# A decoder block on 8 cores: five weight slots instead of four, with keys and masked scores in shared buffers

## The diff under test

The stream passes through five slots. The room comes from two buffers: the turned keys (`KTr`) go into the two buffers of h and x1 (`hx`), and the masked scores (`Am`) get one buffer instead of two. The places where SyncE issues the turns, the stores of y and the loads of x move by one block, since a load now waits for block i - 5. The first casting load is issued before anything else on GpSimd. In the end tile, VectorE's order of gate sum, product and last sum changes, and ScalarE's square of a part follows its own tanh.

```diff
-NSLOT = 4
+NSLOT = 5
-    KTr = [sb("KTr%d" % i, [128, D], BF16) for i in range(2)]
-    Am = [sb("Am%d" % i, [128, 8, 128], BF16) for i in range(2)]
+    Am = sb("Am", [128, 8, 128], BF16)
...
-                    m = pe.matmul(..., KTr[c % 2][:, sl], VT[:, c, sl],
+                    m = pe.matmul(..., hx[c % 2][:, sl], VT[:, c, sl],
...
         def mask(g, c):
             for hf in range(2):
                 b = full(("sc", g, c, hf))
+                if hf == 0 and 4 * g + c > 0:
+                    full(("o", g if c > 0 else g - 1, (c - 1) % NB, 1))
...
             if not new:                       # VectorE, end tile
-                last_gate(g - 1, 0)
-                last_gate(g - 1, 1)
-                last_product(g - 1, 0)
-                for tb in range(1, NB):
-                    if tb + 1 < NB:
-                        last_gate(g - 1, tb + 1)
-                    last_product(g - 1, tb)
-                    if tb + 1 < NB:
-                        last_sum(g - 1, tb - 1)
-                last_sum(g - 1, NB - 2)
+                for tb in range(NB):
+                    last_gate(g - 1, tb)
+                    last_product(g - 1, tb)
+                    if tb > 0:
+                        last_sum(g - 1, tb - 1)
...
+        cast_load(0)                          # GpSimd, start
         pool.wait_ge(s_cD, 3)
         first_x_rsqrt(0)
-        pool.wait_ge(d_x[0][2], 16)
-        cast_load(0)
+        first_x_rsqrt(1)
         cast_load(1)
-        first_x_rsqrt(1)
         first_x_rsqrt(2)
         first_x_rsqrt(3)
         for i in range(2, NSLOT):
             cast_load(i)
...
         def turn_k(g, c):                     # SyncE
             if by_dma(g):
                 sp.wait_ge(s_KF, 4 * g + 4)
-                if c >= 2:
+                if c < 2:
+                    sp.wait_ge(d_x1T[c + 2], n_dma_x1(g - 1))
+                else:
                     b, n = fill[("kv", g, c - 2, 1)]
                     sp.wait_ge(s_full[b], n)
-                sp.dma_start_transpose(out=KTr[c % 2]...
+                sp.dma_start_transpose(out=hx[c % 2]...
...
         sp.dma_start(out=X[0][:, 0, :], in_=x_d[0:128, :]).then_inc(d_x[0][0], 16)
+        sp.dma_start(out=gpre_b[:, :], in_=gpre_d).then_inc(d_a, 16)
         sp.dma_start(out=ident[:, :], in_=ident_d).then_inc(d_a, 16)
-        sp.dma_start(out=gpre_b[:, :], in_=gpre_d).then_inc(d_a, 16)
...
-                    if k == 10:
+                    if k == 11:
                         turn_k(g, 0)
                         turn_k(g, 1)
-                    if k == 15:
+                    if k == 16:
                         turn_k(g, 2)
```

More of the change, by code:

```diff
@@ L361, in kv @@
                     sl = slice((hf * 4 + jj) * 128, (hf * 4 + jj + 1) * 128)
-                    m = pe.matmul(PB[b][:, jj * 128:(jj + 1) * 128], KTr[c % 2][:, sl], VT[:, c, sl],
+                    m = pe.matmul(PB[b][:, jj * 128:(jj + 1) * 128], hx[c % 2][:, sl], VT[:, c, sl],
                                   start=True, stop=True)
@@ L377, in outputs @@
                     o = PB[b][:, jj * 128:(jj + 1) * 128]
-                    m = pe.matmul(o, Am[c % 2][:, j, :], VT[:, c, sl], start=True, stop=not carried)
+                    m = pe.matmul(o, Am[:, j, :], VT[:, c, sl], start=True, stop=not carried)
                     if carried:
@@ L583, in ev_k @@
             b = full(("KT", g, c))
-            act.copy(out=KTr[c % 2][:, :], in_=TB(b)).then_inc(s_evac[b], 1)
+            act.copy(out=hx[c % 2][:, :], in_=TB(b)).then_inc(s_evac[b], 1)
         def logf(g, j):
@@ L641, in state_copy, with gate_tanh, eg_square @@
                 act.copy(out=Sbf[c % 2][:, :], in_=Sst[:, :]).then_inc(s_sbf, 1)
+        def gate_tanh(g, tb):
+            for half in range(2):
+                evac_done(("WG", g, tb, half))
+                gt = tmp[half][:, :] if g + 1 < NT else gate(tb, half)
+                act.activation(out=gt, in_=gt, func=AF.Tanh, scale=0.5).then_inc(s_gt, 1)
+        def eg_square(g, tb):
+            evac_done(("PL", g, tb, 0))
+            evac_done(("PL", g, tb, 1))
+            if tb == 0:
+                act.wait_ge(s_wosq, 8 * (g + 1))
+            else:
+                act.wait_ge(s_egsq, 4 * g + tb)
+            act.activation(out=junk[:, :], in_=wk[tb % 2][:, :], func=AF.Square,
+                           scale=1.0 / 32.0, accum_out=st_wg(tb, 0)).then_inc(s_egsq, 1)
         def o_square(g, c):
@@ L728, in _ @@
                 ev_x1(g - 1, 1)
-            if old:
+            if old and new:
                 for tb in range(NB + 1):
                     if tb < NB:
[L732 to L736, removed]
+                        gate_tanh(g - 1, tb)
+                    if tb == 0:
                         ev_x1(g - 1, 3)
                         last_decays(g)
-                    if tb == 0 and not new:
+                    if tb > 0:
+                        eg_square(g - 1, tb - 1)
+            if not new:
+                for tb in range(NB):
+                    gate_tanh(g - 1, tb)
+                    if tb == 0:
                         x1_cast(g - 1, 3)
                         ev_x1(g - 1, 2)
-                    if tb == 1 and not new:
+                    if tb == 1:
                         ev_x1(g - 1, 3)
[L744 to L752, removed]
+                    eg_square(g - 1, tb)
             if not new:
@@ L936, in mask @@
                 b = full(("sc", g, c, hf))
-                dve.tensor_tensor(out=Am[c % 2][:, hf * 4:(hf + 1) * 4, :],
+                if hf == 0 and 4 * g + c > 0:
+                    full(("o", g if c > 0 else g - 1, (c - 1) % NB, 1))
+                dve.tensor_tensor(out=Am[:, hf * 4:(hf + 1) * 4, :],
                                   in0=PB[b][:, :].rearrange("p (a b) -> p a b", a=4),
@@ L1384, in turn_k @@
                 sp.wait_ge(s_KF, 4 * g + 4)
-                if c >= 2:
+                if c < 2:
+                    sp.wait_ge(d_x1T[c + 2], n_dma_x1(g - 1))
+                else:
                     b, n = fill[("kv", g, c - 2, 1)]
                     sp.wait_ge(s_full[b], n)
-                sp.dma_start_transpose(out=KTr[c % 2][:, :].rearrange("p (j d) -> p j d", j=8),
+                sp.dma_start_transpose(out=hx[c % 2][:, :].rearrange("p (j d) -> p j d", j=8),
                                        in_=KF[:, c, :, :].rearrange("p j t -> p (j t)")).then_inc(d_KT[c], 16)
@@ L1411, in _ @@
             for k in range(n_blk):
[L1412 to L1415, removed]
                 if new and old:
-                    if k == 8:
+                    if k == 1:
+                        turn_h(g, 0)
+                        turn_h(g, 1)
+                    if k == 2:
+                        turn_h(g, 2)
+                    if k == 3:
+                        turn_h(g, 3)
+                    if k == 9:
                         turn_x1(g - 1, 0)
@@ L1420, in _ @@
                         turn_x1(g - 1, 2)
-                    if k == 9:
+                    if k == 10:
                         turn_x1(g - 1, 3)
-                    if k == 10:
+                    if k == 11:
                         turn_k(g, 0)
                         turn_k(g, 1)
-                    if k == 15:
+                    if k == 16:
                         turn_k(g, 2)
-                    if k == 17:
+                    if k == 18:
                         turn_k(g, 3)
-                    if k == 18:
+                    if k == 19:
                         turn_o(g, 0)
-                    if k == 19:
+                    if k == 20:
                         turn_o(g, 1)
-                    if k == 22:
+                    if k == 23:
                         turn_o(g, 2)
-                    if k == 24:
+                    if k == 25:
                         turn_o(g, 3)
@@ L1441, in _ @@
                     store_w(i - 2)
-                if g == 0 and k == 12:
+                if g == 0 and k == 13:
                     sp.dma_start(out=gpost_b[:, :], in_=gpost_d).then_inc(d_g, 16)
@@ L1445, in _ @@
                 i += 1
-                if old and k == (13 if new else 3):
+                if old and k == (14 if new else 3):
                     store_y(g - 1)
-                if nxt and k == 15:
+                if nxt and k == 16:
                     if g == 0:
@@ L1451, in _ @@
                     load_x(g + 1)
-            turn_h(g + 1, 0)
-            turn_h(g + 1, 1)
         for tb in range(NB):
```

## What the kernel has to compute

```python
h = rms_norm(x, g_pre)
u, v, z_a, q, f, inp, z_b, a_a, a_b = split(h @ w_in)          # nine 1024-wide parts
y_a = (gmlp_spatial_gating(gelu(u), gelu(v), ...) * silu(z_a)) @ w_branch_a
forget = lb + (1 - lb) * sigmoid(f)
o = hgrn2_chunked(silu(q) * 128**-0.5, 1 - forget, log(forget), inp)   # gated linear recurrence
y_b = (rms_norm(o, hgrn_norm_g) * silu(z_b)) @ w_branch_b
x = x + rms_norm((sigmoid(a_a) * y_a + sigmoid(a_b) * y_b) @ w_out, g_post)
e = p @ w_ple
x = x + rms_norm(e * sigmoid(x @ w_ple_gate + b_ple_gate), g_ple)
```

## Baseline

| | before |
|---|---|
| median of 3 runs | 3196.95 us (3194.71 to 3531.65) |
| the profiled execution, its own time | 3201.59 us |
| its span, slowest core (core 7) | 3200.0 us |
| the other cores' spans | 3170.5 to 3188.0 us |
| mean granted clock, cores 0 to 5 | 0.993 to 0.995 |
| mean granted clock, cores 6 and 7 | 0.986, 0.985 |
| TensorE busy | 3131.4 us (98%) |
| VectorE, ScalarE, GpSimd busy | 57%, 50%, 22% |
| DMA moved | 596 MB, 186 GB/s |
| casting loads (`s_wslot<-wblk`) | 51, median 15.6 us to landing |
| loads of the bfloat16 copy (`s_wslot<-wsc`) | 365, median 5.6 us to landing |

### Profiler output for the unedited kernel

How to read it: one execution, slowest core, us unless ns; L and a number is a source line. 1 busy time by engine, 2 the same in 40 slices (tenths; PEclk the granted TensorE clock), 3 DMA queues, 4 the chain that set the end, 5 groups by cost and what they waited for, 6 DMA issues and landing times.

```text
span 3200.0 us, 54880 instructions; the slowest of 8 cores (3170.5 to 3200.0 us)
## 1 busy us (share of the span) xinstructions
PE 3131.4 (98%) x16993; PEld 1500.9 (47%) x16993; DVE 1826.1 (57%) x2941; ACT 1595.5 (50%) x3441; POOL 711.5 (22%) x814
## 2 busy tenths in 40 slices
PE   6999899999999999999999999999999999999997
PEld 3444444545444454444444444454444545444453
DVE  3435446565556656556665656656556665656654
ACT  5426436455453654536455463654536455463652
POOL 1222122122222212212122222212212122222213
PEclk9888999999999999999999999999999999999999
DMA  9996787867585676667667575666757657585662
GB/s 194 191 167 167 186 185 233 197 196 212 161 231 163 179 205 171 208 173 212 176 168 217 162 228 161 181 203 172 208 173 209 179 168 218 160 229 161 180 177 93
DMA packets 306186, 596.04 MB, mean 186 GB/s; under 512 B 229744, under 2 KB 230000, under 8 KB 249328
## 3 DMA queue, kind: packets, MB, share of 16 engines
q1 hardware_dynamic: 295968, 534.07, 56.1%
q0 software_dynamic: 9936, 58.46, 11.3%
HBM read 535.58 MB, written 60.82 MB: 186 GB/s over the span
## 4 chain that ended last, share of the span: by engine, by line
PE 91%; DMA 6%; issue 1%; DVE 1%; POOL 0%; ACT 0%; SPq 0%; DVEq 0%; ACTq 0%; POOLq 0%
PE ps_PB L291 52%; PE ps_PB L303 33%; DMA s_wslot<-wblk 3%; PE ps_PB L455 2%; PE ps_PB L388 1%; PE ps_PB L378 1%; PE ps_PB L362 1%; PE ps_PB L380 1%; DMA wsc<-s_wslot 1%; DMA s_hT<-s_hx 1%; DMA s_wslot<-wsc 1%; PE ps_PB L310 0%; PE ps_PB L344 0%; PE ps_PB L346 0%; DMA s_X<-x 0%
## 5 line engine op out<-in xcount | busy, mean ns | idle before, releaser
L291 PE MATMUL ps_PB<-s_hT,s_wslot 128*128 128x512 bf16 x6144 | 1376.9, 381 | 4.4 <-DMA s_wslot<-wblk 3.1
L291 PEld LDWEIGHTS ps_PB<-s_hT,s_wslot 128*128 128x128 bf16 x6144 | 594.0, 98 | 691.5 <-issue 33.5
L303 PE MATMUL ps_PB<-s_wslot,s_hT 128*128 128x512 bf16 x3072 | 698.4, 384 | 25.5 <-DMA s_wslot<-wblk 23.4
L303 PEld LDWEIGHTS ps_PB<-s_wslot,s_hT 128*128 128x128 bf16 x3072 | 298.1, 99 | 373.1 <-issue 48.8
L690 ACT ACTIVATE s_A<-ps_PB 128x512 f32<-128x512 f32 x128 | 76.4, 597 | 533.6 <-PE ps_PB L291 532.6
L1201 POOL TENSOR_TENSOR s_stat<-s_stat,s_neghalf 128x1 f32<-128x1 f32 (+2 forms) x275 | 273.5, 995 | 45.5 <-POOL s_stat L1249 13.5
L937 DVE TENSOR_TENSOR s_Am<-ps_PB,s_trim 128x512 bf16<-128x512 f32 x128 | 82.5, 686 | 329.4 <-PE ps_PB L346 329.4
L303 PE MATMUL ps_PB<-s_wslot,s_vx 128*128 128x512 bf16 x1024 | 246.0, 384 | 6.6 <-DMA s_wslot<-wblk 5.4
L303 PE MATMUL ps_PB<-s_wslot,s_gz 128*128 128x512 bf16 x1024 | 226.9, 383 | 1.6 <-POOL s_gz L1332 0.9
L291 PE MATMUL ps_PB<-s_gz,s_wslot 128*128 128x512 bf16 x1024 | 227.3, 383 | 0.0
L291 PE MATMUL ps_PB<-s_A,s_wslot 128*128 128x512 bf16 x1024 | 227.0, 383 | 0.0
(11 more groups left out here) (113 smaller groups left out, 3830.4 us busy)
## 6 DMA issues: line engine op xcount, KB each, us to landing
s_wslot<-wsc SPq DMA_DIRECT2D x365, 1024.0 KB, 5.6
s_wslot<-wblk POOLq DMA_DIRECT2D x51, 1024.0 KB, 15.6
s_X<-x SPq DMA_DIRECT2D x64, 512.0 KB, 9.4
y<-s_X SPq DMA_DIRECT2D x64, 512.0 KB, 9.6
wsc<-s_wslot SPq DMA_DIRECT2D x26, 1024.0 KB, 13.7
s_pT<-p POOLq DMA_DIRECT2D x16, 256.0 KB, 8.6
s_hT<-s_hx SPq DMA_TRANSPOSE x52, 4.4
s_vx<-s_hx SPq DMA_TRANSPOSE x52, 5.0
```

Of the source, the lines that this page charges most:

```text
L291: m = pe.matmul(PB[b][:, :], w[:, kc, cb * 128:(cb + 1) * 128], rhs[:, kc, :], start=kc == 0, stop=kc == 7)
L303: m = pe.matmul(PB[b][:, :], lhs[:, kc, tb * 128:(tb + 1) * 128], w[:, kc, :], start=kc == 0, stop=kc == 7)
```

## Measured

Faster: a run takes 0.72% less time than it did.

The change makes the kernel 0.7% faster: the ratio of the times is 0.9928, with a 95% interval of 0.9912 to 0.9944, about 23 us of 3196.

The account below looks back on a forecast made before the run. The prediction took TensorE to bound the steady tiles, with gains from the slot only in the first 500 us. Its terms, 14 + 4 + 3 + 1 = 22 us from 3197, gave 3175 us, range 3154 to 3192 us.

Parts of the forecast that it names:

- Steady tiles earn nothing: In the steady tiles TensorE bounds the kernel without a gap, so a fifth weight slot can earn nothing there.
- Waits and clock, 14 + 4 us: In the first 500 us: 14 us back from TensorE's waits for casts, 4 us from the granted clock dipping less.
- That idle DMA time ahead of a wait is what the slot uses: Waits near 270 and 360 us lie behind DMA holes with 5.4 and 7.0 us idle, which a fifth slot would use.
- The first wait, near 125 us, stays: At the 120 us wait transfers were saturated from the start, DMA share 1.02; a slot creates no bandwidth.
- The start, 3 us: First cast issued at the start instead of 12.86 us, sharing queues with x and g_pre: 3 us gained, not 11.
- The end tile, 1 us: In the last tile the product comes before the previous 1.28 us sum, but the gate sum loses run-ahead: 1 us.
- Sharing buffers is free: Keys in the h buffers and one masked-score buffer should cost nothing: every new wait is for work already done.
- The prediction's way to the other side, 3205 us: Fifth cast slows its neighbours and shared h buffers hold a turned key back about 0.5 us a tile: 3205 us.
- A clock of 0.81 that might go, for 3150 us: The profiled core's clock stood at 0.81 from 180 to 260 us; if that goes too, 3150 us is possible.

## Afterwards

### Why the prediction was right in its total, and where its terms were off

The main cause of the measured 23 us is the fifth weight slot: alone, with the start and the end tile of before, with the buffers shared to make its room, it took 20.6 us off (3188.6 to 3168.0 us), and all the rest of the change without it 3.4 us (3185.2 us). Nearly all of it comes in the second tile, where TensorE waited for casting loads. The prediction was 3175 us, from a sum of 14 us fewer waits for casts, 4 us fewer clock dips, 3 us at the start and 1 us in the end tile. The time is about 3173 us. That the total came within 2 us is partly luck: the start gave nothing and the end tile 3.2 us, and the two misses nearly cancel.

**Steady tiles earn nothing: right.** A tile from the fourth on takes 192.0 or 191.6 us in both kernels, to a tenth.

**Waits and clock, 14 + 4 us: right in size.** The slot alone took 20.6 us off the slowest core. Core 0's second tile is 20.4 us shorter, of which 17.4 us are waits of TensorE for casts (27.5 to 10.1 us); the remaining 3 us fit the time at half clock around the waits that went. Its third tile then took 5.7 us more (200.4 to 206.1), with a new wait of 6.0 us for a load of the bfloat16 copy; in the median core the second tile won 14.5 us and the third lost nothing. The 14 us had no working behind it: the two waits that the prediction named hold 12.4 us, and it read them on core 7, which with its stretch at a slower clock waited less for casts than core 0 (32.0 against 46.1 us in all).

**That idle DMA time ahead of a wait is what the slot uses: right in part.** The prediction took the waits near 270 and 360 us to lie behind holes of the DMA that a fifth transfer would fill. On core 0 these waits stand near 262 and 355 us. For the first of them, at the w_ple gate weights, the step is borne out. Before and after, GpSimd issued the first of the two casts at

```profile
247.91 1.15 POOL L1209 DMA_DIRECT2D s_wslot<-wblk  x2
```

```profile
222.53 0.54 POOL L1215 DMA_DIRECT2D s_wslot<-wblk  x1 [6.30 <-PE ps_PB L290]
```

that is, 25 us earlier; the DMA share from 240 to 250 us rose from 0.54 to 1.01, and the wait fell from 8.1 to 3.4 us. The larger wait, at the weight blocks of v (V), has a second cause that the prediction did not have. The casts went out in these moments before (core 0):

```profile
305.68 1.06 POOL L1209 DMA_DIRECT2D s_wslot<-wblk  x2
...
319.33 0.53 POOL L1209 DMA_DIRECT2D s_wslot<-wblk  x1 [12.59 <-PE ps_PB L303]
...
337.45 1.15 POOL L1209 DMA_DIRECT2D s_wslot<-wblk  x2 [10.57 <-DMA wsc<-s_wslot]
```

The last row is the V casts, the first row those of z_a (ZA). With four slots, the first V block goes into the slot of the first ZA block, which is stored in this same tile. The chain of waits shows store and cast one after the other (start us, us, what):

```profile
318.54 18.39 DMA wsc<-s_wslot
...
338.06 24.87 DMA s_wslot<-wblk
```

The second V cast stood behind the first in GpSimd's order, the two moved side by side, and TensorE waited 9.9 us. After the change:

```profile
287.40 0.62 POOL L1215 DMA_DIRECT2D s_wslot<-wblk  x1
...
304.45 0.53 POOL L1215 DMA_DIRECT2D s_wslot<-wblk  x1 [5.01 <-PE ps_PB L302]
312.27 0.53 POOL L1215 DMA_DIRECT2D s_wslot<-wblk  x1 [7.29 <-PE ps_PB L302]
...
320.52 0.61 POOL L1215 DMA_DIRECT2D s_wslot<-wblk  x1 [0.85 <-PE ps_PB L290]
```

The last two are the V casts, 25 and 18 us earlier. Five slots put the first one where a block lay that is not stored in this tile. The second one goes where the first ZA block lay, whose cast (first row) went out 18 us earlier than before, in time in which the DMA had been nearly idle (share 0.17 from 280 to 290 us before, 0.43 after), so that its store was over in time. GpSimd's waits for a store in the second tile, before,

```profile
POOL s_wslot L1209 <- DMA wsc<-s_wslot: 23.3, 2, 12.8
```

are gone after the change, and with the slot alone too. So at V the slot both used idle DMA time and took a store out of the way; how the gain divides between the two is not shown. With four slots and only the choice of the stored ZA block exchanged, the first V cast went out 10 us earlier but the second waited for a store in its turn; the wait at V fell from 7.5 to 3.7 us and the second tile was 5 to 9 us shorter, in a profile with four other cores at a lower clock, but the third tile grew and the whole took 2 us more than before, within the noise. DMA holes remained after the change (share 0.07 at 270 us).

**The first wait, near 125 us, stays: right.** The prediction held that transfers were saturated there and that a slot creates no bandwidth. The DMA share is 1.02 before and 0.99 after, and on core 0 TensorE worked 2.75 of the ten microseconds from 120 us on before and 1.75 after.

**The start, 3 us: nothing.** The first F block was 2 to 3 us earlier, as forecast. But the step from there to the total failed: the first tile took those us back (172.4 to 174.8 us). That fits a tile bound by its transfers: the DMA share before was 0.98 to 0.99 over the first 100 us and 1.02 near 125 us. With the old start put back the change took 3172.5 us instead of 3173.7. On core 0 the chain of after begins with a load of x that took 14.97 us, from 2.45 us on; before it was 9.15 us, from 2.93 on. With the cast issued first, x took nearly 6 us longer, and TensorE waited for the blocks of h that it turns first 20.3 us instead of 15.5. The Trainium skill, "DMA: Bandwidth & Descriptors", section "Issuing engines are not separate DMA queues", says that DMAs of all issuing engines interleave on the same 16 DMA engines; this trace agrees: the load of x that SyncE issued took 14.97 us with GpSimd's cast ahead of it and 9.15 us without.

**The end tile, 1 us: 3.2 us.** The end, from the last tile's U block on, went from 136.3 to 133.1 us. The mechanism was partly missed. The forecast counted only the sum of 1.28 us that had stood before the last product. TensorE itself had waited in the end tile for VectorE's products to free its banks, in core 0 before:

```profile
PE ps_PB L303 <- DVE s_wk L877: 1.2, 1, 1.2
PE ps_PB L310 <- DVE s_wk L877: 1.1, 1, 1.1
```

With each product straight behind its gate sum these waits are gone. That is 2.3 of the 3.2 us; another 0.6 us came off between the last matmul and the end (13.7 to 13.1 us). With only the end tile, the start and the shared buffers changed the end took 133.1 us too, so it does not hang on the slot.

**Sharing buffers is free: right.** With four slots and the shared buffers the second tile took 227.8 us (228.1 before) and the later ones 192.0 and 191.6. The prediction's way to the other side, 3205 us from a turned key held back by 0.5 us a tile and neighbours slowed by the fifth cast, did not come, though the casting loads did take longer each (median 15.6 to 20.7 us).

**A clock of 0.81 that might go, for 3150 us: it went, and the time did not follow.** The core at 0.81 ended at 3200.0 us and no core of after had such a stretch, but in later executions without such a stretch the kernel before took 3197.7 us and the change 3173.7 us beside each other: those 24 us do not come from it.

### What to carry to other kernels

In a ring of buffers, write down for each load what the buffer held before: a load that falls on a buffer which is still being stored pays store and load one after the other. One more buffer can move the load off the stored one and start it in idle DMA time; moving the store to another block may only move the wait. Look at what lies behind a load in its queue as well. A gain at the start counts only if the stage behind it is not bound by the same transfers. When one core's profile shows a clock stretch that others lack, compare a clean core in both traces before crediting it to the change.

### What the runs showed of the hardware

**A clock stretch on two neighbouring cores.** In some executions of four-slot and five-slot kernels, two neighbouring cores (6 and 7, 4 and 5, or 2 and 3, in the profiles) stood at a granted clock of 0.81 for 140 to 161 us while the other six did not. It began 4 to 6 us after the half-clock time at a long wait of TensorE in the first or second tile (at 134 us before, at 235 us with the slot alone), a wait that all eight cores had. This is a level of its own and not, as the section on the time before has it, time spent partly at 1.2 GHz: windows at 180, 220 and 250 us all show 0.81, and group after group of eight matmuls took 2.10 us in it; from the chain of core 7 before:

```profile
140.87 2.10 PE ps_PB L303 x8
```

and of core 0 after:

```profile
141.93 1.73 PE ps_PB L302 x8
```

Its price seems to depend on the tile. The kernel before, whose profile has it in the first tile, took 3195.9 to 3201.6 us in the 5 executions with a core under 0.990 and 3188.6 us without: 7 to 13 us. The slot alone, whose profile has it in the second tile, paid 24 us (3192.4 and 3193.3 us, 3168.0 without), as the spans of that profile show:

```profile
core 2: 3185.6 us, clock 0.986
core 3: 3191.8 us, clock 0.986
core 4: 3169.6 us, clock 0.994
```

A likely reason, which no run isolates, is that the waits for transfers in the first tile hide part of a slower TensorE, and that with five slots the second tile has fewer. The Trainium skill, "TensorE: Matmul & The Clock Gate", Part 1, tells of a limiter that takes a whole die to 13/16 of the clock (0.8125) once three of its cores run dense matmuls. The level agrees. The rest differs, and the measurement decides: here two of the die's four cores had it and the other two did not, and in most of the executions compared here all eight ran dense matmuls at a mean of 0.990 or more.

**Neighbours differ.** Before, one core of each pair at full clock was slower in the second tile (core 0 233.8 us, core 1 225.3; core 3 231.6, core 2 221.6), and the slower one sets the time. After the change all eight took 211.4 to 216.3 us there. So these slower cores won 18 to 20 us there and the faster 7 to 12 us, and the metric, which is the slowest core, shows the larger. Why neighbours differ is not shown.
